# A streaming encoder step in split float32 on one core: x of the next expert in two halves, with the order of the work around it

## The chip, the cores and the metric

The kernel runs on one core of a Trainium2 chip. The metric is the device time of one execution in microseconds. Three executions of the kernel before took 1241.02 to 1243.81 us, with a median of 1243.63.

## The reference

One step of a two-layer encoder over two independent sets of rows: a prompt of 256 rows and a sample of 32 rows that has 512 rows of history. All data are float32, the model width is 1024.

```python
# layer 0: h = h + pool_mixer(rms_norm(h));  h = h + swiglu(rms_norm(h))        (inner width 2816)
# shared:  proj = rms_norm(h) @ w_kvf -> k (normed per head), v, logf = log_sigmoid(...)
# layer 1: q = per-head norm of rms_norm(h) @ w_q
def fox_attend(q, c_q, q_pos, k, v, c_k, k_pos):
    s = einsum('bqhd,bkhd->bhqk', q, k) * HEAD_DIM ** -0.5
    s = s + c_q[...] - c_k[...]                 # running sums of logf
    p = softmax(where(k_pos <= q_pos, s, -inf))
    return einsum('bhqk,bkhd->bqhd', p, v)
# h = h + attention @ w_o
def moe_swiglu(x, w_router, w_gu, w_down):      # 8 experts, the best 2 for each row
    top_v, top_i = top_k(x @ w_router, 2)
    top_w = softmax(top_v)
    gates = sum(one_hot(top_i, 8) * top_w[..., None], -2)
    for e in range(8):
        out = out + gates[..., e:e + 1] * swiglu(x, w_gu[e], w_down[e])
    return out
# outputs: y of prompt and sample, pooling states, k, v and logf of both
```

## The kernel before

Every large product is made three times over: each float32 operand a is split into a high part (rounded to the type that TensorE takes for fast float32) and a low part, a - high. A product is high x high + high x low + low x high (`three`, `products`, line 651). ScalarE writes the high part, VectorE subtracts and writes the low part, TensorE multiplies. That pattern runs through the whole kernel: in the experts the weights are `w_hi` and `w_lo`, the expert's input x is `xh` and `xl`, the inner rows are `hTh` and `hTl`.

The order of the work on each engine is written out by hand: one block of code for each of SP (which issues the loads of the weights), GpSimd (`pool`), TensorE (`pe`), ScalarE (`act`) and VectorE (`dve`). Each engine runs its block from top to bottom, and semaphores (`S(name)`) hold it where it needs another's result.

After layer 0 and the projections come the prompt's attention and the sample's. The sample's attention runs in four steps of four heads: `s_scores`, `s_negmax` and `s_exp`, `s_norm`, `s_turn` (transposes), `s_copy`, `s_values`, `s_out`, then the split `o_high` and `o_low`. Between them TensorE transposes the new keys (`keys_out`) and ScalarE stores them (`keys`). `out_products(d, ks)` is output part d of the product with w_o over the inner parts ks; it needs the low part `wo_low(d // 2)` of the weight and `o_low(k // 2)` of its input. `logits` sums the router's logits as the output parts come, then VectorE finds the best two experts, ranks and masks.

Each expert takes at most 128 rows in a pass. Its weights come as 33 pieces of 128 x 2048 through a ring of 11 (`PIECES`): the inner width is cut into a unit of 256 and five of 512, and the pieces go gate, up, and then the down pieces of the unit before. The last six are up 5 (pieces 27 and 28), down 4 (29 and 30) and down 5 (31 and 32). Pieces are split three ahead into three buffers (`AHEAD`):

```python
def high(it, n):
    piece_landed(act, it, n)
    act.wait_ge(S("a_used"), it * NPIECE + (n + 1 - AHEAD + A_USED))
    act.activation(w_hi[:, n % AHEAD, :], piece(n), ACT.Copy).then_inc(S("a_hi"), 1)
```

`a_used` counts the pieces that TensorE has done with, so piece n + 3 is split when piece n is used up; `low(it, n)` on VectorE follows it. `x_turn` transposes the rows of the next expert into PSUM in the middle of an expert, in two halves of four chunks of 128 features. `rows_high` and `rows_low` make `xh` and `xl` of them near the expert's end, when the last up piece is done. Piece 0 of an expert takes chunks 0 to 7 in turn, three matmuls of 256 columns for each. An inner unit goes through `silu`, `product` (VectorE), `turn` (transposes), `hidden_high` and `hidden_low`. The wait for x at the start of an expert is

```python
if (kind, u, q) == ("gate", 0, 0):
    pe.wait_ge(S("e_xl"), it * 2 + 2)
```

Expert 0 gets its x by a product with a matrix of picks (`pick0`). For the others ScalarE scales the rows (`urows`), GpSimd scatters them to `x_rows` in DRAM by `dest_i`, and loads each expert's 128 rows from there (`load_rows`). An expert's result is copied from PSUM to `ytok` and stored to `y_rows` in DRAM at the start of the next one (`y_copies`), and gathered from there in the last expert, whose own result is added by a product with `turn7` (`y7_hi`, `y7_lo`) at the kernel's end.

Of the kernel before, what the change touches and what calls it, by code (L numbers as in the profile page):

```python
# [10 lines left out]
D = 1024  # L11
FF = 2816
NP, NS = 256, 32
# [6 lines left out]
NE = 8  # L20
# [41 lines left out]
assert NPIECE % RING == 0 and NPIECE % AHEAD == 0  # L62
SUM_AT = {10: 0, 13: 1, 16: 2, 26: 3, 28: 4, 30: 5}
# [6 lines left out]
def build_program(nc, ins, outs):  # L70
# [9 lines left out]
    with ctx:  # L80
# [177 lines left out]
        A_USED, SILU, HM, HTH, HTL, Y_ST = 3, 2, 2, 1, 1, 16  # L258
# [115 lines left out]
        def _(sp):  # L374
# [106 lines left out]
            for half in range(2):  # L481
                for t in range(3):
                    sp.wait_ge(S("y_done"), 3 * half + t + 1)
                    cols = slice(512 * half, 512 * half + 512)
                    if t < 2:
                        sp.dma_start(outs["y_prompt"][0, 128 * t:128 * t + 128, cols], htok[:, t, cols]).then_inc(S("y_out"), 16)
                    else:
                        sp.dma_start(outs["y_sample"][0, :, cols], htok[0:NS, 2, cols]).then_inc(S("y_out"), 16)
# [4 lines left out]
        def _(pool):  # L493
# [116 lines left out]

            def gather(n):
# [9 lines left out]
            pool.wait_ge(S("y_rows"), 16 * NE + Y_ST)  # L621
# [8 lines left out]
            for p in range(1, PASSES):  # L630
                with pool.If(n > p * CAP):
# [5 lines left out]
                    with pool.Fori(0, NE - 1) as e:  # L637
                        next_rows(e, e + p * NE, p)
                    pool.wait_ge(S("e_x"), 2 * NE * (p + 1))
                    pool.wait_ge(S("y_rows"), 16 * (NE * (p + 1) + y_before(p + 1)) + Y_ST)  # L640
# [8 lines left out]
        def _(pe):  # L649
# [12 lines left out]
            pe.wait_ge(S("const"), IDENT)  # L662
            for t in range(2):
# [344 lines left out]
            for j in range(4):  # L1008
                s_turn(j)
                if j < 2:  # L1010
                    keys_out(2 * j)
                    s_scores(j + 2)
                    s_values(j)
                    keys_out(2 * j + 1)
                elif j == 2:
                    s_values(2)
                else:
# [28 lines left out]
            for d in range(KC):  # L1046
# [4 lines left out]
                m = out_products(d, range(KC) if d else range(KC - 2, KC))  # L1051
# [49 lines left out]
            def expert(it, p, last):  # L1101

                def matmuls(n):
# [29 lines left out]

                for n, (kind, u, q) in enumerate(PIECES):
                    if (kind, u, q) == ("gate", 0, 0):
                        pe.wait_ge(S("e_xl"), it * 2 + 2)
# [8 lines left out]
                    matmuls(n)  # L1145
# [34 lines left out]
        def _(act):  # L1180
# [212 lines left out]
            s_exp(2)  # L1393
            keys(1)
            s_copy(1)
            keys(2)
            o_high(0)
            s_exp(3)
            keys(3)
            s_copy(2)  # L1400
            o_high(1)
            wo_high(1)
            s_copy(3)
            keys(4)
            o_high(2)
            keys(5)
            o_high(3)
# [13 lines left out]
            for d in range(KC):  # L1421
# [8 lines left out]
            act.activation(tv[:, 1, 0:2], P[5][:, 0:2], ACT.Sqrt, bias=eps[:, :], scale=1.0 / D).then_inc(S("row_rms"), 1)  # L1430
            act.activation(tv[0:NS, 1, 2:3], P[5][0:NS, 2:3], ACT.Sqrt, bias=eps[0:NS, :], scale=1.0 / D)\
                .then_inc(S("row_rms"), 1)
# [8 lines left out]
            def rows_high(num):  # L1441

                for half in range(2):
# [6 lines left out]
            def y_copies(e, it, p):  # L1450


                act.wait_ge(S("a_used"), it * NPIECE + A_USED)
# [665 lines left out]
```

## Time and profile before

| | |
|---|---|
| median of three runs | 1243.63 us (1241.02 to 1243.81) |
| the profiled execution | 1243.15 us, of it a span of 1241.5 us from the first to the last instruction |
| TensorE busy | 1198.6 us, 97% |
| VectorE busy | 960.7 us, 77% |
| ScalarE busy | 786.1 us, 63% |
| GpSimd busy | 67.0 us, 5% |
| mean granted clock of TensorE | 0.992 of full speed |

Busy time is the time in which at least one instruction of an engine runs. Matmuls overlap, so TensorE's starts tell its pace better than the durations. The idle time of an engine stands in brackets with what ended it. Times in the timeline count from the start of the span. The profile follows one execution; the other times are of executions without it.

### The profile page before, as it was taken

The numbers are of one execution on the slowest core, as the hardware profiler recorded it, in microseconds if no ns is written. First come the engines' busy times: TensorE is split into PE (matmuls) and PEld (weight loads), VectorE is DVE, ScalarE is ACT, GpSimd is POOL, SyncE is SP. The second block draws the span as 40 slices with busy tenths as digits, with TensorE's granted clock in tenths as the row PEclk, the third lists the DMA queues.
The fourth block names the chain that finished last, engine by engine and source line by source line (L and its number), as shares of the span: only waits on it lengthen the run. The fifth ranks groups of instructions, "written<-read, shape, count | busy, mean of one in ns | idle before, by whom it ended". The sixth has DMA issues, their size and how long they took to land.

```text
span 1241.5 us, 18169 instructions
## 1 busy us (share of the span) xinstructions
PE 1198.6 (97%) x6807; PEld 1040.7 (84%) x6809; DVE 960.7 (77%) x954; ACT 786.1 (63%) x809; POOL 67.0 (5%) x114
## 2 busy tenths in 40 slices
PE   7999999999998889999999999999999999999996
PEld 6999999988976877878878888888888888888884
DVE  7765566665755448898898888888888888888996
ACT  5533355643265258777777777777777777777772
POOL 3050200000000003000000000000000000001010
PEclk9999999999999999999999999999999999999999
DMA  9879993342332709999999999999999999999971
GB/s 295 267 255 410 405 358 136 104 168 79 126 108 102 241 35 374 395 385 384 381 385 366 379 379 359 373 381 368 386 381 357 388 379 357 387 363 353 397 267 42
DMA packets 175929, 374.19 MB, mean 301 GB/s; under 512 B 6529, under 2 KB 46529, under 8 KB 175870
## 3 DMA queue, kind: packets, MB, share of 16 engines
q1 hardware_dynamic: 165086, 335.89, 74.5%
q0 software_dynamic: 9536, 33.31, 6.9%
q10 hardware_dynamic: 1248, 4.22, 0.8%
q8 instruction: 36, 0.59, 0.2%
q14 instruction: 23, 0.19, 0.0%
HBM read 341.14 MB, written 32.25 MB: 301 GB/s over the span
## 4 chain that ended last, share of the span: by engine, by line
PE 86%; DVE 6%; ACT 3%; issue 3%; DMA 1%; SPq 0%; DVEq 0%; ACTq 0%
PE P L651 82%; ACT w_hi L1439 2%; DMA ring<-in_w_ffn_gu 1%; PE P L1131 1%; DVE w_lo L1974 1%; DVE xl L1982 1%; PE P L1098 0%; DVE hTl L2003 0%; PE P L903 0%; DVE hT L1998 0%; ACT w_hi L1375 0%; DVE ring L1623 0%; PE P L971 0%; DVE regD L2061 0%; PE P L843 0%
## 5 line engine op out<-in xcount | busy, mean ns | idle before, releaser
L1974 DVE TENSOR_TENSOR w_lo<-ring,w_hi 128x2048 fp32r<-128x2048 f32 x264 | 603.6, 2290 | 88.6 <-ACT w_hi L1439 87.8
L1439 ACT ACTIVATE w_hi<-ring 128x2048 fp32r<-128x2048 f32 x264 | 506.2, 1922 | 186.4 <-PE P L651 181.7
L651 PE MATMUL P<-w_hi,xh 128*128 128x512 f32 (+1 forms) x768 | 291.1, 379 | 4.6 <-DVE xl L1982 2.8
L651 PE MATMUL P<-w_hi,xl 128*128 128x512 f32 (+1 forms) x768 | 286.7, 373 | 0.0
L651 PE MATMUL P<-w_lo,xh 128*128 128x512 f32 (+1 forms) x768 | 286.4, 373 | 0.0
L651 PE MATMUL P<-uh,w_hi 128*128 128x288 f32 x720 | 214.8, 298 | 1.1 <-DVE ul L1613 0.7
L651 PE MATMUL P<-uh,w_lo 128*128 128x288 f32 x656 | 193.2, 294 | 0.0
L651 PE MATMUL P<-ul,w_hi 128*128 128x288 f32 x592 | 174.5, 295 | 0.0
L651 PEld LDWEIGHTS P<-w_hi,xh 128*128 128x128 f32 x768 | 145.5, 189 | 29.4 <-issue 3.0
L651 PEld LDWEIGHTS P<-w_hi,xl 128*128 128x128 f32 x768 | 145.4, 189 | 25.7
L651 PEld LDWEIGHTS P<-w_lo,xh 128*128 128x128 f32 x768 | 145.7, 190 | 23.7
L651 PE MATMUL P<-w_hi,hTh 128*128 128x512 f32 x352 | 138.7, 394 | 9.4 <-DVE hTl L2003 9.4
L651 PEld LDWEIGHTS P<-uh,w_hi 128*128 128x128 f32 x720 | 135.7, 189 | 3.5 <-issue 1.9
L651 PE MATMUL P<-w_hi,hTl 128*128 128x512 f32 x352 | 137.2, 390 | 0.0
L651 PE MATMUL P<-w_lo,hTh 128*128 128x512 f32 x352 | 137.1, 389 | 0.0
L651 PEld LDWEIGHTS P<-uh,w_lo 128*128 128x128 f32 x656 | 123.3, 188 | 0.0
L651 PEld LDWEIGHTS P<-ul,w_hi 128*128 128x128 f32 x592 | 111.1, 188 | 0.2
L651 PEld LDWEIGHTS P<-w_hi,hTh 128*128 128x128 f32 x352 | 66.1, 188 | 26.1 <-issue 11.6
L651 PEld LDWEIGHTS P<-w_hi,hTl 128*128 128x128 f32 x352 | 66.1, 188 | 14.0
L651 PEld LDWEIGHTS P<-w_lo,hTh 128*128 128x128 f32 x352 | 66.1, 188 | 13.3
L1588 DVE TENSOR_TENSOR w_lo<-ring,w_hi 128x2048 fp32r<-128x2048 f32 x21 | 48.1, 2292 | 25.6 <-ACT w_hi L1219 25.6
L1268 ACT ACTIVATE regE<-regE 128x288 f32<-128x288 f32 x22 | 9.8, 445 | 80.1 <-DVE regE L1690 80.1
(335 smaller groups left out, 1225.9 us busy)
## 6 DMA issues: line engine op xcount, KB each, us to landing
ring<-in_w_moe_gu SPq DMA_DIRECT2D x176, 1024.0 KB, 7.4
ring<-in_w_moe_down SPq DMA_DIRECT2D x88, 1024.0 KB, 7.3
ring<-in_w_ffn_gu SPq DMA_DIRECT2D x22, 1024.0 KB, 13.6
x_rows<-QS POOLq DMA_DIRECT2D x23, 512.0 KB, 12.7
ring<-in_w_ffn_down SPq DMA_DIRECT2D x4, 2816.0 KB, 31.7
y_rows<-QS POOLq DMA_DIRECT2D x19, 512.0 KB, 23.4
ring<-in_w_kvf SPq DMA_DIRECT2D x4, 2048.0 KB, 8.7
ring<-in_w_q SPq DMA_DIRECT2D x2, 2048.0 KB, 10.6
```

The costliest lines, as they stand in the source:

```text
L651: return pe.matmul(out, lhsT, rhs, start=start, stop=stop, **kw)
L1131: m = pe.transpose(P[2][:, 128 * f:128 * f + 128], hm[:, 128 * f:128 * f + 128], ident[:, :])
L1268: act.activation(sg[:, f % 2, :], sg[:, f % 2, :], ACT.Silu).then_inc(S("ffn_sg"), 1)
L1439: act.activation(w_hi[:, n % AHEAD, :], piece(n), ACT.Copy).then_inc(S("a_hi"), 1)
L1588: dve.tensor_tensor(ffn_part(w_lo, f), ffn_raw(f), ffn_part(w_hi, f).bitcast(F32), ALU.subtract)\
L1974: dve.tensor_tensor(w_lo[:, n % AHEAD, :], piece(n), w_hi[:, n % AHEAD, :].bitcast(F32), ALU.subtract)\
L1982: m = dve.scalar_tensor_tensor(xl[:, c, :], P[4 + half][:, CAP * (c % 4):CAP * (c % 4) + CAP], g_ffn[:, 1, c:c + 1], xh[:, c, :].bitcast(F ...
```

## The change

It has six parts.

- The x of the next expert is split in halves. The first half of `xh` and `xl` is made after the first of the last two up pieces, ahead of the low part of piece 31, the second half of `xl` after piece 32; TensorE waits for the first half at the start of an expert and for the second at chunk 4.
- The rows of y are copied one half behind each of the first two pieces' splits and stored by GpSimd (`store_rows`), not by ScalarE.
- Expert 0 is written out apart from the loop. The destinations, places and gates of VectorE and the row copies of ScalarE go from ahead of it into it, behind pieces 4, 6 and 8; the two loads of activation tables go ahead of the first `rows_high`, and piece 2 is split before the second half of x.
- The sample's attention has another order on TensorE, ScalarE and VectorE: `out_products` 0 and 1 are laid between the steps, and the router's weights are scaled earlier.
- In the last expert the two pieces of down 5 are multiplied by output halves, so that the first half is done before the second is begun; y of the sample is stored by ScalarE.
- Fourteen transposes of the identity stand at the start on TensorE.

```diff
@@ TensorE: the start
             pe.wait_ge(S("const"), IDENT)
+            for _ in range(14):
+                pe.transpose(P[7][:, 0:128], ident[:, :], ident[:, :])
@@ TensorE: the sample's attention
-            for j in range(4):
-                s_turn(j)
-                if j < 2:
-                    keys_out(2 * j)
-                    s_scores(j + 2)
-                    s_values(j)
-                    keys_out(2 * j + 1)
-                elif j == 2:
-                    s_values(2)
-                else:
-                    keys_out(4)
-                    keys_out(5)
-                    pe.wait_ge(S("wo_lo"), 1)
-                    pe.wait_ge(S("ps_exp"), 4)
-                    out_products(0, range(KC - 2))
-                    s_values(3)
...
+            s_turn(2)
+            keys_out(2)
+            pe.wait_ge(S("wo_lo"), 1)
+            pe.wait_ge(S("ps_exp"), 3)
+            out_products(0, range(0, 2))
+            s_values(2)
+            s_turn(3)
+            keys_out(3)
+            out_products(0, range(2, 4))
+            s_values(3)
+            keys_out(4)
+            out_products(0, range(4, 6))
+            keys_out(5)
+            out_products(1, range(0, 6))
...
-                m = out_products(d, range(KC) if d else range(KC - 2, KC))
+                m = out_products(d, range(KC - 2, KC) if d < 2 else range(KC))
@@ TensorE: an expert
+                            if (kind, u, c) == ("gate", 0, 4):
+                                pe.wait_ge(S("e_xl"), it * 2 + 2)
                             m = products(bank[:, 0:width], three(xh[:, c, :], xl[:, c, :], hi[:, width * j:width * j + width],
...
                     if (kind, u, q) == ("gate", 0, 0):
-                        pe.wait_ge(S("e_xl"), it * 2 + 2)
+                        pe.wait_ge(S("e_xl"), it * 2 + 1)
@@ TensorE: the last two pieces of the last expert
+                def ending():
+
+                    n = last_of("down", 5)
+                    piece_split(pe, it, n)
+                    for half in range(2):
+                        for f in range(4):
...
+                            if half and f % 2:
+                                m.then_inc(S("a_used"), 1)
+                        if half == 0:
+                            m.then_inc(S("y7_mm"), 1)
@@ ScalarE: the opening
             act.wait_ge(S("wo_mm"), KC)
             high(0, 0)
             high(0, 1)
-            rows_high(0)
+            act.wait_ge(S("routed"), TOP2)
+            act.activation(tv[:, 4, :], tv[:, 3, :], ACT.Exp).then_inc(S("router_act"), 1)
+            act.activation(silu_scratch[:, :], one[:, :], ACT.Silu)
+            rows_high(0, (0,))
             high(0, 2)
...
+            rows_high(0, (1,))
+            expert(0, 0, 0, False, True)
+            with act.Fori(1, NE - 1) as e:
@@ ScalarE: an expert
+                    if n < 2:
+                        y_copy(it, p, n, opening)
+                    if opening and n in URO:
+                        scatter_rows(URO[n])
...
-                    if n == last_of("up", 5) and not last:
+                    if (kind, u) == ("up", 5) and not last:
                         piece_used(act, it, n)
-                        rows_high(it + 1)
+                        rows_high(it + 1, (q,))
@@ VectorE: an expert
                     if n == last_of("up", u) and kind == "up":
                         product(u)
+                        if u == 5 and not last:
+                            rows_low(it + 1, (0,))
                     if n + AHEAD < NPIECE:
                         low(it, n + AHEAD)
                     elif not last:
                         low(it + 1, n + AHEAD - NPIECE)
                     if kind == "gate" and n == last_of("gate", u) and u:
                         hidden_low(u - 1)
-                    if n == last_of("up", 5) and not last:
-                        rows_low(it + 1)
+                    if n == last_of("down", 5) and not last:
+                        rows_low(it + 1, (1,))
+                    if opening and n == 4:
+                        destinations()
+                    if opening and n == 6:
+                        places()
+                    if opening and n == 8:
+                        gates()
@@ GpSimd: the experts
             with pool.Fori(0, NE - 1) as e:
                 next_rows(e, e, 0)
+                store_rows(e, e, 0)
+            store_rows(NE - 1, NE - 1, 0)
```

How the instructions stand on an engine, where the prediction speaks of it, is shown in rows: the line, the operation, what it writes and reads, how often, and the semaphores it waits for. First VectorE at the end of an expert, in the kernel before. `hT` is the product of the last unit, `xl` the low part of x, `hTl` that of the inner rows, and `w_lo` the low part of a piece: those here are of pieces 31, 32, and 0 of the next expert.

```order
L1998 TENSOR_TENSOR hT<-hT,P 128x512 [waits a_used]
L1974 TENSOR_TENSOR w_lo<-ring,w_hi 128x2048 [waits a_hi]
L1980 ISA
L1982 SCALAR_TENSOR_TENSOR xl<-P,gains,xh 128x128 [waits e_xh]
L1982 SCALAR_TENSOR_TENSOR xl<-P,gains,xh 128x128 x3
L1980 REGISTER_ALU
L1982 SCALAR_TENSOR_TENSOR xl<-P,gains,xh 128x128 [waits e_xh]
L1982 SCALAR_TENSOR_TENSOR xl<-P,gains,xh 128x128 x3
L2003 TENSOR_TENSOR hTl<-P,hTh 128x512 [waits e_hth]
L1973 REGISTER_ALU
L1974 TENSOR_TENSOR w_lo<-ring,w_hi 128x2048 [waits a_hi]
L1973 ISA
```

And the same place in the changed kernel, in expert 0, where no register work stands between the rows. The four `w_lo` in one row are those of piece 32 and of pieces 0, 1 and 2 of the next expert.

```order
L2070 TENSOR_TENSOR hT<-hT,P 128x512 [waits a_used,e_silu]
L2033 SCALAR_TENSOR_TENSOR xl<-P,gains,xh 128x128 [waits e_xh]
L2033 SCALAR_TENSOR_TENSOR xl<-P,gains,xh 128x128 x3
L2025 TENSOR_TENSOR w_lo<-ring,w_hi 128x2048 [waits a_hi]
L2075 TENSOR_TENSOR hTl<-P,hTh 128x512 [waits e_hth]
L2025 TENSOR_TENSOR w_lo<-ring,w_hi 128x2048 [waits a_hi] x4
L2033 SCALAR_TENSOR_TENSOR xl<-P,gains,xh 128x128 [waits e_xh]
L2033 SCALAR_TENSOR_TENSOR xl<-P,gains,xh 128x128 x3
```

The first four chunks of `xl` have moved from behind one low part to ahead of it, the other four from ahead of `hTl` to behind it and four low parts.

On TensorE the next expert begins with these rows in the kernel before (`e_xl` counts the halves of `xl`):

```order
L1153 UNCONDITIONAL_BRANCH
L1153 ISA
L1138 ISA [waits e_xl]
L245 ISA [waits e_silu]
L651 MATMUL P<-w_hi,xh 128x256 [waits a_lo]
```

In the changed kernel the same start is followed by a second wait, behind twelve matmuls (chunks 0 to 3), of which the last two stand here:

```order
L659 MATMUL P<-w_lo,xh 128x256
L659 MATMUL P<-w_hi,xl 128x256
L1139 REGISTER_ALU
L659 MATMUL P<-w_hi,xh 128x256 [waits e_xl]
L659 MATMUL P<-w_lo,xh 128x256
```

What stood as one wait ahead of all eight chunks is one wait ahead of chunk 0 and one ahead of chunk 4.

The third place is VectorE between the router and the first product of expert 0, in the kernel before (`turn` is the copy of the transposed picks, the first `QS` row the first of 16 small operations for destinations, places and gates):

```order
L1974 TENSOR_TENSOR w_lo<-ring,w_hi 128x2048 [waits a_hi]
L2026 TENSOR_REDUCE most<-P 128x1 [waits rank_mm]
L2027 CAST most_i<-most 128x1 [waits dve_step]
L2029 CAST turn_55<-P 128x288 [waits rank_mm]
L1982 SCALAR_TENSOR_TENSOR xl<-P,gains,xh 128x128 [waits e_xh]
L1982 SCALAR_TENSOR_TENSOR xl<-P,gains,xh 128x128 x3
L1982 SCALAR_TENSOR_TENSOR xl<-P,gains,xh 128x128 [waits e_xh]
L1982 SCALAR_TENSOR_TENSOR xl<-P,gains,xh 128x128 x3
L1974 TENSOR_TENSOR w_lo<-ring,w_hi 128x2048 [waits a_hi] x2
L2033 TENSOR_TENSOR QS<-QS,slot_base 128x24
```

and in the changed one:

```order
L2025 TENSOR_TENSOR w_lo<-ring,w_hi 128x2048 [waits a_hi]
L2106 TENSOR_REDUCE most<-P 128x1 [waits rank_mm]
L2107 CAST most_i<-most 128x1 [waits dve_step]
L2025 TENSOR_TENSOR w_lo<-ring,w_hi 128x2048 [waits a_hi]
L2033 SCALAR_TENSOR_TENSOR xl<-P,gains,xh 128x128 [waits e_xh]
L2033 SCALAR_TENSOR_TENSOR xl<-P,gains,xh 128x128 x3
L2033 SCALAR_TENSOR_TENSOR xl<-P,gains,xh 128x128 [waits e_xh]
L2033 SCALAR_TENSOR_TENSOR xl<-P,gains,xh 128x128 x3
L2025 TENSOR_TENSOR w_lo<-ring,w_hi 128x2048 [waits a_hi]
L2112 CAST turn_55<-P 128x288 [waits rank_mm]
L2025 TENSOR_TENSOR w_lo<-ring,w_hi 128x2048 [waits a_hi]
L2070 TENSOR_TENSOR hT<-hT,P 128x256 [waits a_used,e_silu]
```

The low part of piece 1 has moved ahead of `xl`, the copy of the picks behind it and behind piece 2's low part, and the small operations out of this place.

## Rows read from the trace of the kernel before

**Rows 1.** The page's first part: busy us, share of the span, instructions.

```profile
PE 1198.6 (97%) x6807; PEld 1040.7 (84%) x6809; DVE 960.7 (77%) x954; ACT 786.1 (63%) x809; POOL 67.0 (5%) x114
```

**Rows 2.** TensorE's waits: line, waited for, us in total, times, longest.

```profile
PE P L651 <- DVE hTl L2003: 9.4, 8, 1.2
```

**Rows 3.** Busy time in stretches: stretch, length, busy by engine (count), clock, DMA.

```profile
402.74:409.57 6.83, 6.15 (x29) 5.30 (x28) 3.49 (x4) 2.62 (x5) 1.56 (x3) 0.50 0.26 101
385.21:419.60 34.39, 28.14 (x189) 24.32 (x190) 17.50 (x41) 16.23 (x29) 1.80 (x4) 0.90 0.53 187
412.50:414.50 2.00, 0.00 (x0) 0.00 (x0) 1.20 (x3) 1.48 (x2) 0.23 (x1) 1.00 0.37 44
460.10:463.00 2.90, 0.10 (x1) 0.01 (x1) 2.76 (x10) 2.88 (x6) 0.00 (x0) 1.00 0.00 0
464.17:467.58 3.41, 3.41 (x19) 3.41 (x18) 3.34 (x5) 3.38 (x5) 0.00 (x0) 0.50 0.40 108
1235.55:1241.50 5.95, 0.00 (x0) 0.00 (x0) 0.00 (x0) 0.00 (x0) 0.00 (x0) 0.50 0.34 109
```

**Rows 4.** TensorE's timeline, opening of expert 0: start, us, what, [idle before].

```profile
463.00 0.38 PE L651 MATMUL P<-w_hi,xh 128*128 128x256 f32 x1 [2.80 <-DVE xl L1982]
...
470.34 0.40 PE L651 MATMUL P<-w_hi,xh 128*128 128x512 f32 x1
...
475.02 0.50 PE L651 MATMUL P<-w_hi,xh 128*128 128x512 f32 x1 [1.77 <-DVE w_lo L1974]
```

**Rows 5.** TensorE's timeline from expert 1 to expert 2.

```profile
649.95 0.39 PE L651 MATMUL P<-w_hi,hTl 128*128 128x512 f32 x1
651.58 0.49 PE L651 MATMUL P<-w_hi,hTh 128*128 128x512 f32 x1 [1.25 <-DVE hTl L2003]
...
657.17 0.28 PE L651 MATMUL P<-w_hi,xh 128*128 128x256 f32 x1
...
658.60 0.28 PE L651 MATMUL P<-w_hi,xh 128*128 128x256 f32 x1
...
662.92 0.40 PE L651 MATMUL P<-w_hi,xh 128*128 128x512 f32 x1
```

**Rows 6.** ScalarE's timeline at the opening and from expert 1 to 2.

```profile
456.97 1.14 ACT L1446 ACTIVATE xh<-P,gains 128x128 fp32r<-128x128 f32 x4 [3.40 <-PE P L651]
459.91 1.14 ACT L1446 ACTIVATE xh<-P,gains 128x128 fp32r<-128x128 f32 x4 [1.79 <-PE P L651]
...
646.29 2.15 ACT L1446 ACTIVATE xh<-P,gains 128x128 fp32r<-128x128 f32 x8
648.28 0.65 ACT L1472 ACTIVATE hTh<-P 128x512 fp32r<-128x512 f32 x1
...
657.37 1.92 ACT L1439 ACTIVATE w_hi<-ring 128x2048 fp32r<-128x2048 f32 x1 [0.80 <-PE P L651]
```

**Rows 7.** VectorE's timeline from expert 1 to expert 2.

```profile
646.50 2.28 DVE L1974 TENSOR_TENSOR w_lo<-ring,w_hi 128x2048 fp32r<-128x2048 f32 x1
648.70 2.15 DVE L1982 SCALAR_TENSOR_TENSOR xl<-P,gains,xh 128x128 fp32r<-128x128 f32 x8
650.77 0.68 DVE L2003 TENSOR_TENSOR hTl<-P,hTh 128x512 fp32r<-128x512 f32 x1
...
659.31 2.29 DVE L1974 TENSOR_TENSOR w_lo<-ring,w_hi 128x2048 fp32r<-128x2048 f32 x1 [0.42 <-ACT w_hi L1439]
```

**Rows 8.** Rows of expert 1: load issued, its time to landing, its turn.

```profile
485.82 0.57 POOL L605 DMA_DIRECT2D regE<-x_rows  x1 [5.39 <-DMA x_rows<-regE,dest_i]
...
regE<-x_rows POOLq DMA_DIRECT2D x2, 512.0 KB, 8.2
...
519.95 1.03 PE L1098 MATMUL P<-ident,regE 128*128 128x128 f32 x8
```

**Rows 9.** The last expert's last two pieces on VectorE and TensorE.

```profile
1222.51 2.28 DVE L1974 TENSOR_TENSOR w_lo<-ring,w_hi 128x2048 fp32r<-128x2048 f32 x1
...
1222.64 0.51 PE L651 MATMUL P<-w_hi,hTh 128*128 128x512 f32 x1 [0.71 <-DVE hTl L2003]
```

More of the change, by code:

```diff
@@ L1144, in expert @@
                             pe.wait_ge(S("e_y"), it * 2 + 2 * (1 + y_before(p)))
-                    matmuls(n)
+                    if last and (kind, u) == ("down", 5):
+                        if q == 0:
+                            ending()
+                    else:
+                        matmuls(n)
                     if n == last_of("gate", u) and kind == "gate" and u >= 1:
@@ L1439, in high, with rows_high @@
                 act.activation(w_hi[:, n % AHEAD, :], piece(n), ACT.Copy).then_inc(S("a_hi"), 1)
-            def rows_high(num):
-                for half in range(2):
+            def rows_high(num, halves=(0, 1)):
+                for half in halves:
                     act.wait_ge(S("e_x"), num * 2 + (half + 1))
@@ L1520, in _ @@
                     expert(NE - 1, NE - 1 + p * NE, p, True)
-                    y_copies(NE, NE * (p + 1), p)
+                    for half in range(2):
+                        y_copy(NE * (p + 1), p, half)
+                    act.wait_ge(S("pass_done"), p)
+            for half in range(2):
+                act.wait_ge(S("y_done"), 3 * half + 3)
+                cols = slice(512 * half, 512 * half + 512)
+                act.dma_start(outs["y_sample"][0, :, cols], htok[0:NS, 2, cols]).then_inc(S("y_out"), 16)
         @block.vector
@@ L1975, in low, with rows_low @@
                     .then_inc(S("a_lo"), 1)
-            def rows_low(num):
-                for half in range(2):
+            def rows_low(num, halves=(0, 1)):
+                for half in halves:
                     dve.wait_ge(S("e_xh"), num * 2 + (half + 1))
@@ L1990, in add_rows, with destinations, places, gates @@
                                               ALU.mult, ALU.add))
-            def expert(it, p, last):
+            def destinations():
+                then(dve.tensor_tensor(l2[:, :, :], rank[:, :, :], slot_base[:, :, :], ALU.add))
+                for i, mask in enumerate((m1, m2)):
+                    then(dve.tensor_tensor(key[:, :, :], l2[:, :, :], mask[:, :, :], ALU.mult))
+                    then(dve.tensor_reduce(dest[:, i, :], key[:, :, :], AX.X, ALU.add))
+                dve.tensor_copy(dest_i[:, :, :], dest[:, :, :]).then_inc(S("routed"), 1)
+            def places():
+                for i, mask in enumerate((m1, m2)):
+                    then(dve.tensor_tensor(key[:, :, :], rank[:, :, :], mask[:, :, :], ALU.mult))
+                    then(dve.tensor_reduce(place[:, i, :], key[:, :, :], AX.X, ALU.add))
+            def gates():
+                dve.wait_ge(S("router_act"), 3)
+                then(dve.tensor_scalar(tv[:, 2, :], tv[:, 4, :], 1.0, None, ALU.add))
+                then(dve.reciprocal(tv[:, 5, :], tv[:, 2, :]))
+                then(dve.tensor_tensor(tv[:, 6, :], tv[:, 4, :], tv[:, 5, :], ALU.mult))
+                then(dve.tensor_tensor(gate_a, m1[:, :, NE - 1], tv[:, 5, :], ALU.mult))
+                then(dve.tensor_tensor(gate7, m2[:, :, NE - 1], tv[:, 6, :], ALU.mult))
+                then(dve.tensor_tensor(gate7, gate7, gate_a, ALU.add))
+            def expert(it, p, last, opening=False):
                 def product(u):
```

133 lines of the change are left out of this document (66 added, 67 removed).

## The prediction

> **What bounds the kernel now.** The page says where to look: TensorE is busy for 1198.6 of 1241.5 us [rows 1], so only its waits, its slow clock and its two ends can give time back, and any new wait on it is paid in full. The list of TensorE's waits comes next: the largest is 9.4 us in 8 times for the low part of the inner rows, `hTl` [rows 2], once at the end of each expert. Then come the stretches before the experts. From 385.21 to 419.60, the sample's attention, TensorE is busy 28.14 of 34.39 us; in its last third the clock is granted at 0.50 for 6.83 us [rows 3]. At the opening of expert 0 there is a wait of 2.80 us for `xl` and one of 1.77 for a weight's low part [rows 4].
>
> The end of an expert decides the forecast. Read the three engines side by side for the change from expert 1 to 2. TensorE's piece 31 starts 1.63 us after the matmul before it (649.95 to 651.58), where 0.23 is normal, because `hTl` is late [rows 5]. ScalarE splits the next x, eight chunks, from 646.29, before it makes `hTh` at 648.28; its split of piece 2 of the next expert starts at 657.37, after TensorE has ended piece 32 [rows 6]. VectorE takes a weight's low part (2.20 us from start to next start, 646.50 to 648.70), then eight chunks of `xl` (2.07 us), then `hTl`; the low part of that piece 2 runs from 659.31 [rows 7]. TensorE's next expert begins at 657.17, and its chunk 4 is its 13th matmul, at 658.60 [rows 5].
>
> **The change part by part.**
>
> Sample attention. The sums of output parts 0 and 1 are laid between the inner steps, and a whole batch of key turns no longer stands ahead of them. The work stays; what can go is idle time, 34.39 - 28.14 = 6.25 us, and the loss at half clock, half of the 6.15 us busy at 0.50, 3.1 us [rows 3]: 9.3 at most. ScalarE is busy 16.23 and VectorE 17.50 of the 34.39 us, so neither sets the pace by its load. Walking the new order with the durations of the old one I find each input ready 0.3 us or more before its use. I take 9.0. The low bound is 3.1, if the small matmuls still wait for their chain and only the clock recovers.
>
> Opening of expert 0. ScalarE's first `xh` half runs from 456.97 for 1.14 us, the second from 459.91 [rows 6]. VectorE no longer copies the transposed picks before `xl`, so the first half of `xl` is there 1.04 us after 458.1, before TensorE is free at 460.1 [rows 3]. Piece 0 starts at 460.2 instead of 463.00 [rows 4]. Twelve matmuls take 1.43 us [rows 5]; the second half of `xl` is there at 461.05 + 1.04 + 0.13 = 462.2, which costs 0.6. Piece 0 ends at 463.7, piece 1 (2.88) at 466.5, piece 2 (2.79, half of 651.58 to 657.17) at 469.3. Its low part is made right behind `xl`, by 464.3, since ScalarE splits it before the second half of x. Piece 3 starts at 469.3 instead of 475.02 [rows 4]: 5.7 gained, with the two table loads and the three row copies off this path. Bounds: 1.8, the last wait alone, and 6.5.
>
> Expert 0 afterwards. The row copies, the destinations and the gates now sit inside it. Destinations and gates add about 3 us to VectorE, which is nearly full there, and the scatter can start only after piece 8, some 22 us later than before (nine pieces of 2.8 less the copies' old place). Before, the load of x for expert 1 was issued at 485.82 and its turn began at 519.95, 34 us apart, and such a load took 8.2 us [rows 8]. With the scatter 22 us later in the expert and the turn 3 earlier in it (the 1.77 wait and the slow clock are gone) some 9 us are left. I take 1.5 us for all of this, between 0 and 5.
>
> End of each expert, first half of x. ScalarE and VectorE now do four chunks, not eight, between the inner product and `hTl`. VectorE: product until 646.50, four chunks until 647.53, low part of piece 31 until 649.73, `hTl` until 650.41, TensorE 0.13 later at 650.54 instead of 651.58: 1.04 gained, 7 times, 7.3 us. It can't be more than the 8.7 us of seven such waits [rows 2], nor less than nothing.
>
> End of each expert, second half of x. Here the order matters. The four chunks of the second half stand on VectorE behind four low parts, the last of which is that of piece 2 of the next expert. That one needs ScalarE's split, which needs the buffer of piece 32, so it can't start before TensorE has ended the expert. In the times of the old trace: piece 32 ends, the split starts at 657.37, the low part at 659.31 and ends its slot at 661.51; four chunks start there, the last at 662.29, ending at 662.63; TensorE sees it at 662.76. It has reached chunk 4 at 658.60 and stands: 4.15 us [rows 5 to 7]. Nothing hides it, since TensorE takes matmuls in order and both other engines have filled their three buffers. Behind the waiting matmul stands all of the next expert, and ScalarE's split of piece 3 waits for piece 0. Before, that half was done at 650.8, far ahead. Seven turns: 29.1 us. Bounds 27 and 31.
>
> The clock after such a wait. After 2.90 us with next to no matmul (460.10 to 463.00) the granted clock fell to 0.50, that is 1.2 GHz, for 3.41 us from 464.17, and at the kernel's end, with no matmul left, it stands at 0.50 from 1235.55; after 2.00 us of idle (412.50 to 414.50) it stayed at 2.4 GHz [rows 3]. Two first pieces in the low stretch took 7.34 us (463.00 to 470.34) [rows 4] where they take 5.75 (657.17 to 662.92) [rows 5]: 1.6 us for one fall. The new wait is longer than the 2.90, so I count one fall for each; where the fall comes inside the wait, a part of it costs nothing. I take 1.3, seven times: 9.1. Bounds 0, and two falls each, 22. The Trainium skill (TensorE: Matmul & The Clock Gate, section HAM oscillation — how this bites in real kernels) says that a loop which waits in every pass can lose the full clock in every pass. By that rule all seven waits pay a fall and the sum is as it stands; if the clock only falls at an opening, the sum is 9.1 lower.
>
> Kernel's end. The last two pieces run by output halves, so the first matmul needs both low parts. The second starts at 1222.51 and takes 2.2, so it is there at 1224.8, where TensorE now starts at 1222.64 [rows 9]: 2.1 later. The first half's split then hides under the second half's matmuls, and the sample's rows leave by ScalarE's queue beside SP's. I take +0.8, between -1 and +2.
>
> At nothing: y rows stored by GpSimd, whose engine is nearly idle (67.0 us [rows 1]) and whose next reader is the next expert; if that store were late, only the gathers of the last expert would feel it. The 14 transposes at the start fill a wait for x.
>
> Sum: -9.0 - 5.7 + 1.5 - 7.3 + 29.1 + 9.1 + 0.8 = +18.5 us. On the profiled execution's 1243.15 us (span 1241.5 and 1.65 around it) that gives 1261.7; its time is 0.5 below the median of the three runs.
>
> **The rivals.** *The wait without the clock.* The wait is there but the clock holds, because TensorE is dense up to it and after it, unlike at the opening: 1243.15 + 18.5 - 9.1 = 1252.6. *Two falls.* The clock stays low longer, as for the 6.83 us in the sample's attention [rows 3]: 3.2 for each wait, 1243.15 + 18.5 - 9.1 + 22.4 = 1275. *The second half is in time*, the other side. If VectorE's chunks were ready by 658.60, the gains stay alone: -9.0 - 5.7 - 7.3 + 1.5 + 0.8 = -19.7, so 1223.5. This needs the four chunks to run before the low part of piece 2, and the new order has them behind. It decides from 19.7 / 7 = 2.8 us per turn: a shorter wait at full clock makes the kernel faster, a longer one slower. Against it stands that ScalarE's split begins only at 657.37, and 1.94 + 2.20 + 1.25 us of it and VectorE's work follow.
>
> **How the numbers follow.** The likeliest, one wait and one fall at each of seven turns, has 0.62 and a range of its own from 1255 to 1268 (the attention's gain down to 3.1, falls of 0.9 to 1.6). The wait without the clock has 0.20, two falls 0.10, the second half in time 0.07; 0.01 is left for no change. The range from 1250 to 1271 holds the first two. Less than 0.3% is about what a measurement of this kernel can't tell from no change. So faster 0.07, the same 0.02, slower 0.91.
>
> **What would show it.** Right: in the list of waits `hTl` shrinks below 4 us and a new line for `xl`, seven or eight times, about 4 us each, leads it; an expert's period grows by 3 to 5 us; the clock row shows stretches of 0.50 at each expert's start; logits of output 0 come some 9 us earlier, expert 0's piece 3 some 14.7. Wrong: `xl` is waited for less than 3 us, or VectorE's chunks of the second half are seen before its low part of piece 2.

## The result and the profile after

The changed kernel takes 1269.55 us (median of 4 runs, 1267.31 to 1270.79) beside 1243.53 for the kernel before (1241.02 to 1243.81): 1.0209 times as long, interval 1.0195 to 1.0224. The forecast was 1261.7 with a range of 1250 to 1271. The profiled execution took 1270.79 us with a span of 1268.9, so 27.4 us more span than before.

First the page of the changed kernel, busy us of each engine and the granted clock in 40 slices (to set beside [rows 1]), then its list of TensorE's waits (engine, line, waited for, us in total, times, longest), to set beside [rows 2].

```profile
PE 1213.4 (96%) x6823; PEld 1054.5 (83%) x6823; DVE 961.9 (76%) x954; ACT 786.4 (62%) x809; POOL 75.5 (6%) x122
...
PEclk9999999999999999989999999998999999998999
```

```profile
PE P L659 <- DVE xl L2033: 28.4, 8, 4.0
PE P L659 <- DVE w_lo L2025: 3.2, 2, 3.0
...
PE P L659 <- DVE hTl L2075: 1.6, 7, 0.3
PE P L1114 <- DMA regE<-x_rows: 1.6, 1, 1.6
```

The wait for `hTl` has shrunk from 9.4 to 1.6 us, and that for `xl`, 2.8 us in one wait before [rows 4], leads with 28.4 in eight. TensorE's busy time has grown by 14.8 us although its work has not: 14 transposes apart, the matmuls are the same. Busy time that grows without work is a sign of a slower clock, and the three 8s in the clock row lie where experts 1, 4 and 7 start.

Now the change from expert 1 to expert 2, the three engines side by side (start, us, what, [idle before]): TensorE (beside [rows 5]), VectorE ([rows 7]), ScalarE ([rows 6]).

```profile
646.73 0.49 PE L659 MATMUL P<-w_hi,hTh 128*128 128x512 f32 x1 [0.21 <-DVE hTl L2075]
...
657.83 0.39 PE L659 MATMUL P<-w_hi,xh 128*128 128x256 f32 x1 [3.94 <-DVE xl L2033]
```

```profile
645.92 0.68 DVE L2075 TENSOR_TENSOR hTl<-P,hTh 128x512 fp32r<-128x512 f32 x1
646.52 4.48 DVE L2025 TENSOR_TENSOR w_lo<-ring,w_hi 128x2048 fp32r<-128x2048 f32 x2
651.73 2.29 DVE L2025 TENSOR_TENSOR w_lo<-ring,w_hi 128x2048 fp32r<-128x2048 f32 x1 [0.72 <-ACT w_hi L1477]
654.45 2.29 DVE L2025 TENSOR_TENSOR w_lo<-ring,w_hi 128x2048 fp32r<-128x2048 f32 x1 [0.43 <-ACT w_hi L1477]
656.66 1.12 DVE L2033 SCALAR_TENSOR_TENSOR xl<-P,gains,xh 128x128 fp32r<-128x128 f32 x4
```

```profile
652.50 1.92 ACT L1477 ACTIVATE w_hi<-ring 128x2048 fp32r<-128x2048 f32 x1 [0.80 <-PE P L659]
660.29 1.91 ACT L1477 ACTIVATE w_hi<-ring 128x2048 fp32r<-128x2048 f32 x1 [5.88 <-PE P L659]
```

Read it from the right end. TensorE stands at chunk 4 until 657.83. The four chunks of `xl` start at 656.66, right behind the low part of piece 2 (654.45). That low part stood 0.43 us for ScalarE's split of 652.50, and this one stood for TensorE, which had to end the old expert. So TensorE waits for VectorE, which waits for ScalarE, which waits for TensorE. VectorE also had time to spare: 0.72 us idle before 651.73.

The granted clock stands in the windows: stretch, length, busy by engine (count), clock, DMA share, GB/s. The first and third rows are the slow stretches behind the waits of the first and second turn, the second row the idle time of the second turn; the fourth is the router, the fifth the sample's attention ([rows 3] has it before), the last the 24 matmuls of expert 7's last two pieces.

```profile
556.11:562.91 6.80, 6.10 (x28) 6.11 (x29) 1.83 (x4) 2.67 (x3) 0.00 (x0) 0.50 1.03 403
653.90:657.83 3.93, 0.00 (x0) 0.00 (x0) 3.45 (x6) 0.51 (x1) 0.00 (x0) 1.00 0.93 354
658.46:661.89 3.43, 3.43 (x18) 3.43 (x18) 0.00 (x0) 1.60 (x1) 0.00 (x0) 0.50 0.98 357
440.00:450.20 10.20, 9.49 (x43) 8.83 (x44) 8.22 (x23) 7.75 (x9) 0.00 (x0) 0.50 0.09 30
...
386.72:411.10 24.38, 24.38 (x190) 22.02 (x190) 15.06 (x39) 15.98 (x30) 1.82 (x4) 1.00 0.55 188
...
1250.82:1256.38 5.56, 5.56 (x24) 4.58 (x25) 1.73 (x2) 0.60 (x1) 0.00 (x0) 1.00 0.00 0
```

All seven waits have a stretch at 0.50 (1.2 GHz) around or behind their end: 3.4 us long at four, 6.8 at three. Piece 0 of the experts starts at 551.22, 652.29, 752.16, 851.95, 952.84, 1052.69 and 1152.39, so the period, 95.21 before, is 99.7 to 99.9 after a short stretch and 100.9 to 101.1 after a long one.

### The profile page after: what moved, and what is told of

Read it like the earlier page. It is cut to its first block, busy times and chain, and to the rows that moved or that the text cites. A ratio compares the mean times of both kernels' runs of the same rounds, so it can differ in the third digit from the quotient of the medians.

```text
span 1268.9 us, 18149 instructions
## 1 busy us (share of the span) xinstructions
PE 1213.4 (96%) x6823; PEld 1054.5 (83%) x6823; DVE 961.9 (76%) x954; ACT 786.4 (62%) x809; POOL 75.5 (6%) x122
## 4 chain that ended last, share of the span: by engine, by line
PE 81%; DVE 7%; issue 4%; ACT 4%; DMA 3%; POOL 1%; SPq 0%; DVEq 0%; POOLq 0%; ACTq 0%
PE P L659 78%; ACT w_hi L1477 3%; DVE w_lo L2025 2%; DMA ring<-in_w_ffn_gu 1%; DVE xl L2033 1%; PE P L1149 1%; POOL x_rows L598 1%; DMA regE<-x_rows 1%; DMA x_rows<-regE,dest_i 1%; DVE hT L2070 1%; DVE hTl L2075 1%; PE P L1114 0%; PE P L913 0%; DVE regD L2040 0%; DVE ring L1675 0%
## 5 line engine op out<-in xcount | busy, mean ns | idle before, releaser
L659 PE MATMUL P<-w_hi,xh 128*128 128x512 f32 (+1 forms) x768 | 298.0, 388 | 28.7 <-DVE xl L2033 28.4
L659 PE MATMUL P<-w_hi,xl 128*128 128x512 f32 (+1 forms) x768 | 291.9, 380 | 0.0
L659 PE MATMUL P<-w_lo,xh 128*128 128x512 f32 (+1 forms) x768 | 291.9, 380 | 0.0
L659 PEld LDWEIGHTS P<-w_hi,xh 128*128 128x128 f32 x768 | 151.3, 197 | 55.0 <-DVE xl L2033 30.0
L659 PEld LDWEIGHTS P<-w_hi,xl 128*128 128x128 f32 x768 | 151.1, 197 | 25.7
L659 PEld LDWEIGHTS P<-w_lo,xh 128*128 128x128 f32 x768 | 151.6, 197 | 23.6
```

Of the source, the lines that this page charges most:

```text
L659: return pe.matmul(out, lhsT, rhs, start=start, stop=stop, **kw)
```

## The experiments

The theory: the place of four chunks on VectorE makes all seven waits, and these take the clock with them. Its rivals: the loss belongs to another part of the change (the y rows' store by GpSimd, the order on ScalarE), or the slow matmuls behind a wait are slow for another reason than the wait. Each run's time stands beside runs of the kernel before that were made with it.

**The second half early.** Four chunks stand behind the low part of piece 0 of the next expert.

```diff
-                    if n == last_of("down", 5) and not last:
+                    if (kind, u, q) == ("down", 4, 1) and not last:
                         rows_low(it + 1, (1,))
```

> The changed kernel with one thing moved: VectorE makes the second half of xl behind the low part of piece 0 of the next expert instead of behind that of piece 2. Theory (the place of those four chunks causes the whole loss at the seven expert ends: waits of 3.94 to 4.00 us and the slow clock behind them): the growth of the period from 95.21 us to 99.7 to 101.1 goes, and the 1.15 us that the inner product's low part gained stay, so a period of about 94.1, some 43 us less in all: 1226. Rival (VectorE is full there, and four chunks put ahead of two low parts only move the wait to piece 1 or 2): about 1 us for each turn stays as a wait for w_lo: 1233. Second rival (the loss comes from the store by GpSimd or from something else in the change): 1265 to 1269.

Measured: 1227.28 us (before 1242.77; ratio 0.9876, 0.9859 to 0.9894). Its list of TensorE's waits, and VectorE from expert 1 to 2:

```profile
PE P L659 <- DVE w_lo L2025: 3.2, 2, 3.0
...
PE P L659 <- DVE hTl L2075: 1.5, 7, 0.3
...
PE P L659 <- DVE xl L2033: 0.8, 1, 0.8
```

```profile
637.91 4.49 DVE L2025 TENSOR_TENSOR w_lo<-ring,w_hi 128x2048 fp32r<-128x2048 f32 x2
642.31 1.12 DVE L2033 SCALAR_TENSOR_TENSOR xl<-P,gains,xh 128x128 fp32r<-128x128 f32 x4
643.34 2.29 DVE L2025 TENSOR_TENSOR w_lo<-ring,w_hi 128x2048 fp32r<-128x2048 f32 x1
645.83 2.29 DVE L2025 TENSOR_TENSOR w_lo<-ring,w_hi 128x2048 fp32r<-128x2048 f32 x1 [0.20 <-ACT w_hi L1477]
```

The waits at the seven turns are gone; the one `xl` wait left is the opening's. The chunks fell where VectorE had been idle, and the low parts behind them are no later for TensorE. The period is 94.15 us (549.53 to 643.68). 42.3 us hung on the place of one call.

The same kernel a second time:

> The same kernel as the one with the second half early, run once more for a look at the spread of one kernel between two profiles. Theory: the same time within 0.3%, 1226. Rival: a clock that falls at random at the expert ends shows as several us of difference.

Measured: 1226.73 us. The two profiles differ by more than the totals show: this one is 1.9 us ahead at expert 1 and gives 1.3 back at the end. At both places the granted clock differs: 3.4 us at 0.50 in the router beside 10.2, and 6.8 at the end beside 3.4.

**The split alone.** The kernel before with `rows_high` and `rows_low` by halves and the wait ahead of chunk 4, placed as the change places them.

```diff
-                        rows_high(it + 1)
+                        rows_high(it + 1, (q,))
...
+                        if u == 5 and not last:
+                            rows_low(it + 1, (0,))
...
-                    if n == last_of("up", 5) and not last:
-                        rows_low(it + 1)
+                    if n == last_of("down", 5) and not last:
+                        rows_low(it + 1, (1,))
```

> The kernel before with one part of the change alone: x of the next expert in two halves, the second half of xl behind the low part of piece 2 on VectorE, and TensorE's wait for it ahead of chunk 4. Everything else stands as before. Theory (this part makes the loss by itself): seven turns of 4.5 to 5.9 us, 1243.5 + 35.7 = 1279. Rival (a part of the loss at the expert ends comes from the y rows' store by GpSimd or the new order on ScalarE): clearly less, 1255 to 1270.

Measured: 1277.87 us (ratio 1.0285, 1.0268 to 1.0303), 35.1 us more than before. Its list of waits:

```profile
PE P L651 <- DVE xl L1984: 29.3, 8, 3.9
...
PE P L651 <- DVE w_lo L1976: 4.1, 1, 4.1
```

The split makes the loss without any other part of the change. Its periods are 99.7 to 100.9 us, like those of the changed kernel.

**The split alone, second half early.** The same, with the one line moved as above.

> The kernel before with the split of x alone, as in the run of the split alone (1277.87), but with the second half of xl behind the low part of piece 0. Theory (the first half's term of the prediction, 1.04 us for each of seven turns, stands alone once the second half is in time): 1242.7 - 7.3 = 1235.4. Rival (the 1.06 us by which the period is shorter in the other runs comes from the y rows' store leaving ScalarE): 1242.7.

Measured: 1238.58 us (10 runs, 1233.98 to 1240.57; before 1241.9; ratio 0.9964, 0.9950 to 0.9978). The period is 94.17 us, as with GpSimd's store (94.15), so the store is worth nothing there, and the first half gains its 1.04 us a turn. The total gained only 3.3 of 7.3 us: in this profile the stretch from the first logits to the turn of expert 1's x takes 104.16 us (418.78 to 522.94) where it took 100.10 before (419.85 to 519.95). Of the 4.06 us, 1.51 are lost up to the end of expert 0's wait for a weight's low part (475.46, and 475.02 before [rows 4]), with the router at 0.50 for 10.2 us beside 3.4, and 2.55 behind that wait, at a clock of 0.50 from 474.33, where it had been full before:

```profile
474.33:481.16 6.83, 5.70 (x15) 4.43 (x15) 5.81 (x4) 2.80 (x3) 5.93 (x3) 0.50 0.98 333
```

That wait is 4.12 us long instead of 1.77: counted from the first logits, TensorE came to it 0.8 us earlier and the low part 1.5 us later.

**The wait filled.** The changed kernel, with work for TensorE during the wait.

```diff
                             if (kind, u, c) == ("gate", 0, 4):
+                                for _ in range(17):
+                                    mm(P[4][:, :], xh[:, 0, :], w_hi[:, 0, 0:512], True, True)
                                 pe.wait_ge(S("e_xl"), it * 2 + 2)
```

> The changed kernel with the wait filled: ahead of TensorE's wait for the second half of xl, 17 matmuls of 512 columns into a bank that is free there, about 3.85 us at 0.227 us each, whose result nobody reads (they are work added, none is left out). Theory (the clock falls because TensorE stands idle for 4 us): the waits stay in length but the granted clock stays at 2.4 GHz, so the falls' price, 14.7 us over seven turns as read from the periods, comes back: 1255. In the first expert, where chunk 4 is waited for only 0.77 us, the filling itself costs some 3 us: 1258. Rival (the matmuls behind the wait are slow for another reason, such as late weights): no gain, 1269 or some us more.

Measured: 1258.43 us (before 1242.77; ratio 1.0134, 1.0116 to 1.0152), 11.1 us less than the changed kernel with more work in it. From expert 1 to 2, TensorE's timeline and a window around it:

```profile
652.22 4.49 PE L659 MATMUL P<-w_hi,xh 128*128 128x512 f32 x18
656.54 0.28 PE L659 MATMUL P<-w_lo,xh 128*128 128x256 f32 x1
```

```profile
651.00:662.00 11.00, 10.94 (x71) 9.69 (x70) 6.83 (x7) 5.64 (x5) 0.00 (x0) 1.00 0.83 316
```

The delay is nearly the same, 17 matmuls instead of an idle engine, and the clock stays at 2.4 GHz. The period is 98.3 to 98.4 us (552.36 to 650.79 to 749.15), 4.2 above that with the half early and, turn by turn, 1.4 to 2.6 below the changed kernel's. At these turns it is the idle time that lowers the clock, not late weights or the order.

**The second half between.** The four chunks behind the low part of piece 1.

```diff
-                    if n == last_of("down", 5) and not last:
+                    if (kind, u, q) == ("down", 5, 0) and not last:
                         rows_low(it + 1, (1,))
```

> The changed kernel with the second half of xl behind the low part of piece 1 of the next expert (the changed kernel has it behind that of piece 2, the run with the half early behind that of piece 0). By the trace of the changed kernel that low part ends its slot 2.7 us earlier, so TensorE's wait at chunk 4 should be 1.3 us instead of 3.94. Theory (only a long wait takes the clock with it): seven waits of 1.3 us and no fall: 1227.3 + 9.1 = 1236.4. Rival (any wait there takes the clock): 1.6 us more for each of seven, 1247.6.

Measured: 1237.86 us (before 1241.9; ratio 0.9966, 0.9953 to 0.9979). The wait from expert 1 to 2, and the window around it:

```profile
647.73 0.39 PE L659 MATMUL P<-w_hi,xh 128*128 128x256 f32 x1 [1.22 <-DVE xl L2033]
```

```profile
646.30:653.00 6.70, 5.48 (x42) 5.15 (x41) 5.16 (x7) 4.05 (x5) 0.00 (x0) 1.00 1.00 360
```

No fall in the window nor at the other six turns, and periods of 95.6 to 95.7 us, 1.5 more than with the half early. A wait of a third of the length costs little more than itself.

**The sample's order as before.** The half early, with the sample's order on three engines put back (from before): the four turns with scores and values on TensorE, `keys`, `s_copy` and `o_high` on ScalarE, `s_out`, `o_low`, `wo_low` and the scaling of the router's weights on VectorE.

> The kernel with the second half early, with the sample's attention and the order of the out projection's first parts put back as before the change on TensorE, ScalarE and VectorE. Theory (that new order gains the 10.0 us that stand between the start of the sample's first turn and the first logits in the two traces): 10 us more, 1237.3. Rival (a part of the gain is given back at the router or in the opening, which wait for something else): 4 to 7 us more, 1231 to 1234.

Measured: 1235.21 us (before 1242.62; ratio 0.9939, 0.9924 to 0.9955), 7.9 us more than the half early. At its piece 0 of expert 0 it stands 9.96 us behind the second profile of the half early (459.51 and 449.55), which had the same short slow stretch in the router. Between these two profiles the order gains its 10 us. The medians show 7.9: the first profile of the half early has the long slow stretch in the router (piece 0 at 451.26), and the second gives 1.2 us back at the end by a longer one there; that this holds for the executions without a profile is not shown.

**The end whole.** The half early, with pieces 31 and 32 of expert 7 as before the change, and ScalarE's two splits of the result behind piece 32 (not in the lines below).

```diff
-                    if last and (kind, u) == ("down", 5):
-                        if q == 0:
-                            ending()
-                    else:
-                        matmuls(n)
+                    matmuls(n)
```

> The kernel with the second half early, with the last two pieces of expert 7 as they were before the change: piece 31 whole, then piece 32, and ScalarE's two splits of the result behind piece 32. Theory (the output halves cost at the end, since their first matmuls wait 2.99 us for the low part of piece 32, where the old order waited 0.71 us for hTl, and give back only the 0.7 us for the result's split): 1.5 us less, 1225.8 beside 1227.3. Rival (the split of the first half under the second half's matmuls is worth more than the wait): 1 us more, 1228.3.

Measured: 1223.24 us (ratio 0.9849, 0.9835 to 0.9862), 4.0 less than the half early, more than the 1.5 expected. The windows over the 24 matmuls of these two pieces say why: first the half early, in its two profiles, then the end whole.

```profile
1206.20:1213.26 7.06, 7.06 (x24) 5.68 (x25) 1.73 (x2) 0.60 (x1) 0.00 (x0) 0.77 0.01 2
```

```profile
1204.31:1212.62 8.31, 8.31 (x24) 6.61 (x25) 1.73 (x2) 0.60 (x1) 0.00 (x0) 0.64 0.01 2
```

```profile
1202.42:1208.00 5.58, 5.58 (x24) 4.43 (x24) 3.33 (x2) 0.00 (x0) 0.00 (x0) 1.00 0.00 0
```

The same 24 matmuls take 7.1 and 8.3 us, and 5.6 with the end whole. The wait of 3.0 us for the low part of piece 32 takes the clock as well, in four of the six profiles that have it. In the changed kernel's own it did not (5.56 us at 1.00, above), and there the end took 1.5 us longer than before.

**Late sums.** The half early, with the last two of VectorE's sums of gathered rows behind the low part of piece 32.

```diff
-SUM_AT = {10: 0, 13: 1, 16: 2, 26: 3, 28: 4, 30: 5}
+SUM_AT = {10: 0, 13: 1, 16: 2, 26: 3, 31: 4, 32: 5}
```

> The kernel with the second half early, with VectorE's last two sums of gathered rows moved behind the low part of piece 32 (they stood ahead of it and behind it). Theory (that low part begins 1.3 us earlier, and the first matmul of the output halves waits 1.7 us instead of 2.99): 1226.0 beside 1227.3. Rival (hTl, not the sum, holds the low part back, or the sums now stand ahead of the result's low part): no gain, 1227.3.

Measured: 1226.98 us (ratio 0.9871, 0.9856 to 0.9886), no difference from the half early. The wait fell from 3.0 to 2.15 us, not to 1.7, since ScalarE's split now came 0.38 late; and in the profile the clock fell behind this wait too, about 1.3 us after TensorE had started again. It fell as well at the wait for the rows of x in expert 0, 2.03 us long here (3.4 us at 0.50 from 508.97), where waits of 1.3 to 1.8 us in the other profiles were not followed by a fall. This profile is the slowest of the kernel's four runs, 1228.96 us.

**The best kernel.** The half early, the end whole and the late sums, and in expert 0 the copies for the scatter earlier.

```diff
-URO = {4: 0, 6: 1, 8: 2}
+URO = {2: 0, 3: 1, 5: 2}
...
-                    if opening and n == 4:
+                    if opening and n == 3:
                         destinations()
```

> The kernel with the second half early, and with three things more: the last two pieces as before the change, the last two sums behind the low part of piece 32, and in expert 0 the row copies and destinations placed two to three pieces earlier, so that the scatter and the load of x for expert 1 come earlier. Theory (the wait of 1.5 to 1.8 us for the rows of x in expert 0 goes, 1.5 us at the end by the order of pieces and 0.7 for hTl): 1223.3. Rival (the copies now stand ahead of splits that the opening needs, and TensorE waits for w_lo there instead): 1225.5 to 1228.

Measured: 1220.36 us (ratio 0.9820, 0.9806 to 0.9833). The wait for the rows of x in expert 0 is gone from the list, and no `w_lo` wait came in its place.

**Two trials on it.** Four transposes of the identity ahead of each of two waits in the router; and the best kernel without the 14 transposes at the start.

> The best kernel so far (second half early, end as before, late sums, scatter early; 1220.36) with four transposes of the identity into a free bank ahead of TensorE's wait for the router's masks and four ahead of its wait for the picks, work added whose result nobody reads. Two profiles of one kernel differ there: the granted clock is 0.50 for 3.4 us or for 10.2 us, 1.7 us of time apart. Theory (TensorE's short waits between small matmuls let the clock fall, and filling two of them shortens the slow stretch): 1 to 3 us less, 1217.4 to 1219.4. Rival (the small matmuls themselves, not the gaps, let it fall): no gain or 0.5 us more, 1220.4 to 1220.9.

> The best kernel so far (1220.36) without the 14 transposes of the identity at the start, which the change added. Theory (they fill a wait for the rows of x and nothing else): the same, 1220.4 within 0.3%. Rival (they raise the clock ahead of the first matmuls, or delay these): 1 us or more on either side.

Measured: 1218.76 us (0.9820, 0.9808 to 0.9833) and 1219.11 us (0.9818, 0.9806 to 0.9831). Neither differs from the best kernel by more than the intervals. The slow stretch in the router was 3.4 us in both profiles, with and without the filling, as in some of the others, so the filling shows no gain. The clock averaged over the whole kernel is 0.998 in two of the five executions with the filling, above all of the best kernel's (0.992 to 0.995), so an effect in some executions is not excluded. The 14 transposes are worth nothing that can be measured.

## Why the prediction was right

The direction and the cause were right, and the time lies 7.9 us above the forecast. It is inside the stated range by 1.5 us, and 1.5 us above the range from 1255 to 1268 that the likeliest case had of its own, so the size was missed. Term by term, from the two profiled executions (27.4 us beside 18.5; the terms' errors cancel in part, and 6.4 of the 8.9 us are the clock's). The seven turns together are 35.7 us: expert 1's to expert 7's start 571.3 to 601.2 us (+29.9), expert 7 up to its last low part 89.3 to 96.0 (+6.7), the end of expert 0 -0.9.

| term | predicted | measured | from |
|---|---|---|---|
| sample's attention | -9.0 | -10.0 | 34.39 to 24.38 us for the stretch |
| opening of expert 0 | -5.7 | -3.8 | end of that stretch to piece 3: 55.4 to 51.6 us |
| expert 0 afterwards | +1.5 | +2.5 | piece 3 to the turn of x: 44.9 to 47.4 us, with a wait of 1.6 us for the rows of x |
| first half of x | -7.3 | -7.4 | 95.21 to 94.15, 7 times (half early) |
| second half of x | +29.1 | +27.6 | waits of 3.94 (six) and 4.00 |
| the clock behind it | +9.1 | +15.5 | what is left of the seven turns' 35.7 |
| the end | +0.8 | +1.5 | last low part to the end of the span: 19.0 to 20.5 us |
| the start | 0 | +1.5 | start of the sample's stretch, 385.21 to 386.72 |

**What was mis-sized** is the clock, the term "one fall for each" at 1.3 us. Every wait did pay a fall, as the rule of the Trainium skill (TensorE: Matmul & The Clock Gate, section HAM oscillation — how this bites in real kernels) has it for a loop that waits in every pass; the trace agrees seven times of seven. But the sum took 1.3 from a range with "two falls" at 3.2 on its other end, and the chip did both: three turns stayed slow for 6.8 us. Above the period with the half early and the wait itself, the four turns with a stretch of 3.4 us paid 1.6 to 1.8 us and the three with 6.8 us 2.8 to 2.9, so 2.2 on average where 1.3 was taken. The prediction had gone from 1.6 down to 1.3 because a part of a fall inside the wait should cost nothing; at the three turns where the fall came 0.7 to 1.1 us ahead of the wait's end, the most was paid.

The sign that was named for the period, 3 to 5 us more, was passed too: 4.5 to 5.9 came. Of the other signs, the first logits came 8.6 us earlier for 9, and piece 3 of expert 0 12.3 for 14.7. The filled wait bounds the term from the other side: it gives 13.6 us back over the seven turns, with 4.2 instead of 4.0 us for the delay. So the term is 13.6 to 15.5, and what lies between is not told apart. The rival of the waits without the clock holds for waits of 1.2 us (the second half between), not for these.

**The second half of x** went as it was worked out, link by link: the wait at chunk 4, the four chunks behind the low part of piece 2, that one behind ScalarE's split, that one behind TensorE. 4.15 us were predicted from the old trace, 3.94 to 4.00 came. The rival with the second half in time, 1223.5, is the half early, 1227.28; most of the 3.8 us between the two is the end, where 4.0 us came and 0.8 was counted.

**The opening** gained less because the router ran at half clock for 10.2 us. The kernel before had 3.4 us there, which the prediction did not read:

```profile
453.94:457.35 3.41, 3.41 (x18) 3.41 (x17) 1.82 (x3) 0.38 (x2) 0.00 (x0) 0.50 0.03 10
```

The length is not the change's: the same kernel (the half early) had 10.2 us in one profile and 3.4 in the other, 1.6 us of time apart between the masks and the picks' turn. With the short stretch (the end whole) the way from the first logits to piece 0 took 40.1 us beside 43.2 before and 41.9 in the changed kernel. **The end** was taken too low: 2.1 us of wait were counted, 2.28 came (2.99 beside 0.71 [rows 9]), and only 0.7 was given back, where 1.3 was counted. **The start** is not the change's either: the half early, with the same code there, has 385.03, and that with the late sums 386.67. The three profiles that start the stretch late (this one, the late sums, the filled wait) have a wait of 1.5 us for an `hT` in layer 0 (at 24.37 us) that the others do not have. **At nothing**: GpSimd's store (94.15 beside 94.17 us a period) and the 14 transposes cost nothing, as forecast.

The attention's 10.0 lies above the bound of 9.3 that was read as its idle time and half its slow time; where the other 0.7 comes from was not traced.

## What to carry to other kernels

When an operand is split to let one half go earlier, the other half needs a place too: write down, for the engine that makes it, what stands ahead of it and what that waits for, and look for a loop back to the engine that will use it. Put the late half in the engine's last idle gap ahead of the loop, not at the end of the list. And price a wait of TensorE by the clock as well as by its length: here 4 us of idle cost about 6, and 1.2 us cost about 1.5.

## What the runs showed that was not expected

The slow stretch came in two lengths, and which one went with where it began. At the three long turns it began 0.7 to 1.1 us before TensorE started again (at 556.1, 856.5 and 1156.8, against 556.81, 857.48 and 1157.92) and lasted 6.8 us; at the four short ones it began between 0.4 us before and 0.6 after (658.47 against 657.83) and lasted 3.4. The seven turns of the split alone repeat it: the two that began about 1.0 us before lasted 6.8 us, the five from 0.3 us before to 0.6 after 3.4. So the clock's price of one wait of 4 us is 1.6 to 1.8 or 2.8 to 2.9 us by where it falls, and two executions of one kernel differ by some us without any change: in the router 10.2 and 3.4 us at half clock, at the end of the half early's two profiles 3.4 and 6.8.

The prediction read from the kernel before that 2.00 us of idle left the clock up [rows 3]. The same wait, 2.06 us, has a fall 0.4 us behind its end in the split alone (below), and one 0.2 and 0.6 us ahead of its end in the two other changed kernels with the sample's old order (412.89 against 413.14 in the split alone with the half early, 411.76 against 412.38 in the sample's order as before):

```profile
410.05:412.11 2.06, 0.01 (x1) 0.00 (x0) 1.20 (x3) 1.53 (x2) 0.23 (x1) 1.00 0.94 231
412.47:415.88 3.41, 3.41 (x17) 3.41 (x16) 2.73 (x6) 0.60 (x1) 0.00 (x0) 0.50 1.05 401
```

So one trace in which a wait of about 2 us cost no clock does not show that such a wait is free.

In the router TensorE ran at 0.50 while it was busy for 9.49 of 10.20 us, with no wait over 0.55 us from its masks on. What lowers the clock there was not settled; filling two of its gaps showed no gain.
